# Three latent value products ahead of the third sparse score, the gates' exponential in attention's program and the values' rounding behind the first two exponentials

**Profiler page.** One profiled execution on the slowest core, in us unless ns is written; L12 is line 12 of the kernel. 1 busy time (PEld: TensorE's weight loads), 2 busy tenths in 40 slices (PEclk: granted clock), 3 DMA queues, 4 the chain that ended last, 5 costly groups with the idle time before them and its releaser, 6 DMA issues. The chain is left out here.

```text
span 1117.2 us, 17074 instructions; the slowest of 8 cores (1102.5 to 1117.2 us)
## 1 busy us (share of the span) xinstructions
PE 1044.4 (93%) x4911; PEld 855.1 (77%) x4911; DVE 793.7 (71%) x1108; ACT 510.4 (46%) x881; POOL 335.8 (30%) x292
## 2 busy tenths in 40 slices
PE   2889999999999999999999999999997999979896
PEld 2678878888888888877777887999996557867685
DVE  3776878677777687567858888563744458888997
ACT  0444323232323232233555454452575455769784
POOL 0011656555555565310122000000000222524452
PEclk9889999999999999999999999799998999989998
DMA  8913454646454545477799630146331005399970
GB/s 243 284 46 114 133 189 151 189 151 189 145 184 150 169 148 182 136 213 220 222 283 292 204 112 20 41 117 223 102 115 49 22 1 210 121 321 296 331 249 19
DMA packets 129542, 183.95 MB, mean 165 GB/s; under 512 B 14042, under 2 KB 71834, under 8 KB 129451
## 3 DMA queue, kind: packets, MB, share of 16 engines
q1 hardware_dynamic: 118220, 147.74, 42.4%
q0 software_dynamic: 11232, 35.13, 10.8%
HBM read 168.32 MB, written 12.59 MB: 162 GB/s over the span
## 5 line engine op out<-in xcount | busy, mean ns | idle before, releaser
L1259 DVE SCALAR_TENSOR_TENSOR late_part_late<-ada_rows,far_silu_c,late_part_late 128x1024 f32<-128x1024 f32 x56 | 101.2, 1807 | 22.7 <-DMA ada_rows<-in_w_ada 22.7
L550 ACT ACTIVATE ffn1A_t_hi<-ffn1A_t 128x512 fp32r<-128x512 f32 x80 | 48.6, 630 | 111.9 <-POOL ffn1A_t L542 90.1
L674 PE MATMUL ffn_banks<-ffn1S_s_hi,ffn1A_t_hi 128*128 128x512 f32 x240 | 93.8, 391 | 0.0
L674 PE MATMUL ffn_banks<-ffn1S_s_hi,ffn1A_t_lo 128*128 128x512 f32 x240 | 93.4, 389 | 0.0
L674 PE MATMUL ffn_banks<-ffn1S_s_lo,ffn1A_t_hi 128*128 128x512 f32 x240 | 93.4, 389 | 0.0
L930 PE MATMUL ffn_banks<-ffn1B_d_hi 128*128 128x512 f32 x188 | 74.4, 396 | 3.6 <-DVE ffn1B_d_lo L908 3.1
L726 DVE TENSOR_TENSOR ffn1A_u<-ffn1A_u,ffn_banks 128x512 f32<-128x512 f32 x60 | 41.0, 683 | 51.3 <-PE ffn_banks L674 41.4
L570 DVE TENSOR_TENSOR ffn1A_t_lo<-ffn1A_t,ffn1A_t_hi 128x512 fp32r<-128x512 f32 x80 | 69.2, 891 | 6.9 <-ACT ffn1A_t_hi L550 6.9
L930 PE MATMUL ffn_banks<-ffn1B_d_hi,ffn1B_d_lo 128*128 128x512 f32 x188 | 73.7, 392 | 0.0
L930 PE MATMUL ffn_banks<-ffn1B_d_lo,ffn1B_d_hi 128*128 128x512 f32 x188 | 73.7, 392 | 0.0
L542 POOL TENSOR_TENSOR ffn1A_t<-ffn_raw_u,ffn_raw_g 128x512 f32<-128x512 f32 x20 | 26.2, 1310 | 140.1 <-DMA ffn_raw_u<-in_ffn_wu 125.8
(11 more groups left out here) (500 smaller groups left out, 3044.2 us busy)
## 6 DMA issues: line engine op xcount, KB each, us to landing
ada_rows<-in_w_ada POOLq DMA_DIRECT2D x56, 512.0 KB, 4.8
ffn_raw_g<-in_ffn_wg SPq DMA_DIRECT2D x22, 512.0 KB, 5.2
ffn_raw_u<-in_ffn_wu SPq DMA_DIRECT2D x22, 512.0 KB, 6.0
early_w<-in_w_ada SPq DMA_DIRECT2D x16, 512.0 KB, 10.6
over_values_slot<-in_ffn_wg SPq DMA_DIRECT2D x3, 2048.0 KB, 11.7
hidden<-ffn1A_c SPq DMA_DIRECT2D x22, 256.0 KB, 6.3
hidden<-ffn1A_u SPq DMA_DIRECT2D x22, 256.0 KB, 6.8
ffn1R_pair<-hidden POOLq DMA_DIRECT2D x22, 256.0 KB, 8.2
```

The source lines that it names most:

```text
L550: act.activation(self.b_hi[w][:, :], self.block_of(w), ACT.Copy).then_inc(self.rounded, 1)
L674: last = pe.matmul(out, b[w][:, cols], u[a][:, c, :], start=(not joins and c == 0 and m == 0), stop=(c == KC - 1 and m == 2), skip_group_c ...
L1259: dve.scalar_tensor_tensor(out=part_late[:, v, :], in0=ada[:, n % 2, :], scalar=silu_c[:, k:k + 1], in1=part_late[:, v, :], op0=ALU.mult, ...
```

**Starting point.**

- median of the two runs shown: 1138.62 us (1118.33 and 1158.90)
- the profiled execution, its own time: 1118.77 us
- its span, slowest core (core 3): 1117.2 us
- spans of the eight cores: 1102.5 to 1117.2 us
- busy: PE, DVE, ACT, POOL: 1044.4, 793.7, 510.4, 335.8 us
- DMA, mean over the span: 165 GB/s

**Task.**

```python
h = u @ w_in
q_a, kc, vc, ksl, vsl, kwn, vwn, gate_logits, cq, ckv, k_rope = split(h)
# sparse heads (8, in 2 groups): three branches, each with its own keys and values
gates = sigmoid(gate_logits)
o_nsa = gates[0] * o_compressed + gates[1] * o_selected + gates[2] * o_window   # each softmax(q k^T) v
# latent heads (8): keys and values are products of the normed latent rows
kv = rms_norm(ckv) @ w_ukv            # k_nope (64 wide) and v (64 wide) for each head
o_mla = softmax(causal(q_nope k_nope^T + q_rope k_rope^T)) @ v
y = concat(o_nsa, o_mla) @ w_out
```

**Modification.** Four edits, all around the seam between `project_in` and `Attend`:

- `plan` puts the first three stages of unit 1 one place earlier, ahead of the third score of unit 0 instead of behind it.
- `staged[1]` lists the six value tiles first, and the three key pieces behind them, so that the three that go ahead are value tiles. They write `v_m`, which does not lie over `h_all`; the wait for the low values moves from PE's first stage step to its first `apply`, and on ACT from the first ring step to the first key piece.
- The gates' exponential becomes the first instruction of ACT's program in attention; the addition on DVE goes behind the first row maximum.
- The rounding of the values on ACT goes behind the first two exponentials (two instructions behind each), and the low values on DVE go one score later (behind the second and third maximum).

Nothing else is added or removed: no product, copy or DMA.

```diff
-            act.activation(gates[:, :], h_own[:, HO_GATE:HO_GATE + N_GATE], ACT.Exp, scale=-1.0).then_inc(gate_exped, 1)
-            act.wait_ge(taken, rows_before(5))
-            for br in range(2):
-                first = (0, WINDOW_FIRST)[br]
-                for g in range(GROUPS):
-                    rows = h_all[:, first:TT, col_v[br] + g * HD:col_v[br] + (g + 1) * HD]
-                    act.activation(v[:, br, g, first:TT, 0:HD], rows, ACT.Copy).then_inc(v_hi_done, 1)
...
-            dve.wait_ge(gate_exped, 1)
-            dve.tensor_scalar(gates[:, :], gates[:, :], 1.0, None, ALU.add).then_inc(gates_made, 1)
...
                 pe.wait_ge(seen_placed, 2)
+
+            def values_known(self, pe):
                 pe.wait_ge(v_split, 2 * GROUPS)
+
+            def exp_gates(self, act):
+                act.activation(gates[:, :], h_own[:, HO_GATE:HO_GATE + N_GATE], ACT.Exp, scale=-1.0).then_inc(gate_exped, 1)
+
+            def add_gates(self, dve):
+                dve.wait_ge(gate_exped, 1)
+                dve.tensor_scalar(gates[:, :], gates[:, :], 1.0, None, ALU.add).then_inc(gates_made, 1)
+
+            def high_values(self, act, br):
...
+                    act.activation(v[:, br, g, first:TT, 0:HD], rows, ACT.Copy).then_inc(v_hi_done, 1)
...
-        scoring[at:at] = [("stage", n, y) for y in u.before]
+        early = BANKS if n == 1 else 0
+        scoring[at:at] = [("stage", n, y) for y in u.before[early:]]
+        if early:
+            scoring[at - 1:at - 1] = [("stage", n, y) for y in u.before[:early]]
...
             elif kind == "apply":
                 j = self.turn_no[("turn", n, k)]
+                if (n, k) == (0, 0):
+                    self.begun.values_known(pe)
...
     def act(self, act):
+        self.begun.exp_gates(act)
+        first_key = next(x for x in self.order["act"] if x[0] == "stage" and x[2][0] == "k")
...
-            if self.ring_no.get(step) == 0:
+            if step == first_key:
                 self.begun.rows_read(act)
...
                 made.then_inc(self.exped, 1)
+                if m < 2:
+                    self.begun.high_values(act, m)
...
-            if step in (("score", 0, 0), ("score", 0, 1)):
-                self.begun.low_values(dve, k)
+            if step == ("score", 0, 0):
+                self.begun.add_gates(dve)
+            elif step in (("score", 0, 1), ("score", 0, 2)):
+                self.begun.low_values(dve, k - 1)
...
-    staged = {0: [], 1: [("k", 0, 1)] + [("v", i) for i in (0, 1, 2, 3, 6, 7)] + [("k", 2, 0), ("k", 3, 0)], 2: [("k", 0, 0)],
+    staged = {0: [], 1: [("v", i) for i in (0, 1, 2, 3, 6, 7)] + [("k", 0, 1), ("k", 2, 0), ("k", 3, 0)], 2: [("k", 0, 0)],
```

More of the change, by code:

```diff
@@ L2093, in first_product @@
                 pe.wait_ge(seen_placed, 2)
+            def values_known(self, pe):
                 pe.wait_ge(v_split, 2 * GROUPS)
+            def exp_gates(self, act):
[4 more added lines that the diff above has]
+            def high_values(self, act, br):
+                first = (0, WINDOW_FIRST)[br]
+                for g in range(GROUPS):
+                    rows = h_all[:, first:TT, col_v[br] + g * HD:col_v[br] + (g + 1) * HD]
+                    act.activation(v[:, br, g, first:TT, 0:HD], rows, ACT.Copy).then_inc(v_hi_done, 1)
             def gates_known(self, dve):
```

**Effect.** Run time went down by 0.71%.

The change brings the kernel to **0.9929** of its time before (95% interval 0.9907 to 0.9951), the same at the 2% at which kernels are told apart here and, by the interval, a gain of 0.5 to 0.9%. The median over all 30 executions is 1118.06 us against 1122.56 before. In almost half of them the cores of one die, sometimes of both, show a lower granted clock, and the ratio leaves those out; the others, with the profiled one, have a median of 1112.05 (1109.73 to 1121.10). The profiled execution took 1113.29 us, against 1118.77 before. The forecast was 1112.0, between 1109 and 1118.

What follows compares the result with a forecast made beforehand. At the seam the prediction saw ACT's chain as the bound, leaving PE idle 5.10 us and its clock lowered. 4.84 + 0.87 + 1.56 - 0.5 = 6.8 us off 1118.77 gave 1112.0 us, range 1109 to 1118.

Steps and rivals of the forecast that it cites:

- Gap: PE idle between second and third score: three value tiles put there shrink it from 5.10 to 0.26, gaining 4.84 us.
- the tile starts at 856.51: PE's first value tile ahead of the third score starts 0.36 us after DVE frees the last key bank at 856.15.
- New wait at the fourth product: PE's fourth value tile waits for DVE's subtraction to free the first tile's bank: 0.5 us lost.
- A: PE's stretch from first score to first window score, 28.37 us before; its gain is given as forecast at 6.77.
- Clock: With PE's idle stretch filled, the third score and the next product run at full rate, saving 0.87 and 1.56 us.
- The rival of six products at half rate: New wait sends PE to 1.2 GHz; six products behind it take 3.28 us each, total 1121.4 us; chance 0.05.
- ACT: ACT's queue at attention's start: one table load, first exponential at 857.5, second at 859.6 to 860.7, then first tile's copy.
- What lies at nothing: Two moves costed at nothing: SP's rotary key copies starting near 866, not 861.5, and the gates' addition behind first maximum.
- The rival of a gain lost behind the change: The tail waits for something that does not move, so the time stays at 1118.8 us; chance 0.08.
- the dip at the window scores: PE's clock fall, 0.68 between 885 and 890: could go, 1.6 us more gain, or a longer wait could cost clock again.
- B: PE's stretch from first window score to first latent score, median 28.32 us before; order behind fourth score forecast unchanged.
- the distance is the same as before: Sign: from the fourth score, near 873.6 instead of 880.3, to the end nothing changes; growth would mean gain lost behind.

Runs made afterwards that it cites:

- the repeated run: The changed kernel, unaltered, measured once more in five rounds against the kernel before: ratio 0.9945 (0.9928 to 0.9962).

**Why the prediction was right, and where it was off.**

**Gap.** The mechanism held, and the term of the sum that was mis-sized is this one: forecast a gap of 0.26 and a gain of 4.84 us, measured 0.80 and 4.30. The step that failed is "the tile starts at 856.51": I priced DVE's word to PE with one hand-over (0.36) and did not count the fulfilled waits written behind it. The experiment with the late wait put last shows them, 0.67 us.

**New wait at the fourth product.** Forecast 0.5, measured none, and that is the same 0.5 us seen from the other end. DVE's first subtraction was to start 6.05 us behind the end of the low keys (862.2 - 856.15); it started 863.51 - 857.51 = 6.00 behind. Since PE was ready for the fourth product 0.52 us later than forecast (864.64 against 862.74 + 1.38 for the later start), the bank was free in time. So the two errors cancel: 0.26 + 0.5 = 0.76 forecast as lost in all and 0.80 measured, and A's gain, forecast as 6.77 (fourth score 880.34 less 873.57), measured 6.70. Both ends of that difference were forecast 0.4 us later than the rows have them (879.91, and 874.59 - 1.38 = 873.21), which cancels.

**Clock.** 0.87 and 1.56 us: right, and the two together are shown by themselves (2.42 us) where idle products filled the gap. The rival of six products at half rate is out for this kernel: the granted clock is 1.00 through all six.

**ACT.** The estimates hold, 1.38 us being added for the later start: first maximum forecast at 857.58, row 857.54; first exponential 858.88, row 858.86; second 860.98, row 861.01; first copy 862.88, row 862.82. Only one table load is left, and the gates' exponential starts at 857.95, right behind its end (856.66 + 1.28 = 857.94). The Trainium skill, "ScalarE: Activation LUTs", section "What ACT_TABLE_LOAD costs", would have put a drain of about 1380 ns at a switch; this row shows none, and going by the row was right. ACT's part is not what the sum rests on, however: without it, the products ahead of the third score still give 6.24 us of A.

**What lies at nothing.** SP's rotary copies do wait longer for the low values, 8.5 us against 4.0, and cost nothing that shows: the first latent score starts at 906.7. The rival of a gain lost behind the change is out by the repeated run: lost, the ratio would be 1.0, and the interval is 0.9928 to 0.9962.

**Bounds, and where luck helped.** That the dip at the window scores could grow or go was a fair bound. Over the cores the median of B stayed (28.32 and 28.46), but on the slowest core B grew by 1.4 us with the dip, and only a stretch behind it that was 1.5 us shorter on that core made "the distance is the same as before" come out; that was luck. The forecast of 1112.0 lies 1.3 us under the profiled execution. Nearly all of that is the later start: the sum was made on core 3, and the slowest core of the new execution came to the scores 1.38 us later. That the median of 1112.05 falls on the forecast almost exactly is luck too, as the executions behind it go from 1109.73 to 1121.10. The dip alone does not spread them: in both profiles of the kernel with idle products at the window scores no core has it, and the first six whole times of that kernel still go from 1106.77 to 1112.77.

**What to carry to other kernels.**

Price an idle gap on PE by what fills it and by what it costs behind it: here 4.3 us of filled time and 2.4 us of clock, and the work that filled it was already in the program. When two edits shorten the same wait, their gains do not add (6.2 and 3.1 alone, 6.7 together), so time each alone before keeping both. And where an engine passes several waits in a row, the one that ends last belongs at the end, but look at once for the next wait that takes its place: here 0.64 us won ahead of the first product left 0.17 of A.

**What was not expected of the hardware.**

A wait that was fulfilled long ago is not free on PE when it stands behind the one that decides: with six of them moved ahead of it, PE started 0.67 us sooner behind DVE's last word.

Half the idle time left two thirds of the clock's cost. Behind 5.10 us of idle time the third score and the first product ran at half rate, 2.4 us in all; behind 2.71 us the score ran at 2.4 GHz and the product behind it still at 1.2, which cost 1.6. And two waits of 0.85 and 1.45 us, with one window score between them, cost nothing on some cores, 1.6 us on others and 2.9 on the rest (B 26.8, 28.4 and 29.7); nine idle products took that loss away on all eight.
